# An expert layer's closing norm: half of the last scatter's sums read from PSUM banks that TensorE has filled with H

## The chip, the core and the metric

The kernel runs on one core of one Trainium2 chip. The core has five engines with instruction streams of their own that wait for each other by semaphores: TensorE (PE, matrix products; its weight loads are listed as PEld), VectorE (DVE), ScalarE (ACT), GpSimd (POOL) and SyncE (SP, which here issues DMAs). TensorE writes into PSUM, eight banks of 128 x 512 float32; DVE and ACT read the banks, POOL does not. Everything is float32. The metric is the device time of one execution in microseconds (us); the kernel before takes 1896.12 us as the median of 3 runs (1895.49 to 1898.88).

## The reference

A trunk of four residual layers over 256 tokens of width 1024. Each has a token mixer (layers 0 and 3 gated DeltaNet, layer 1 differential attention, layer 2 gated MLP), a norm, a mixture of 16 experts, and a second norm, the closing norm of the expert layer:

```python
def layer_norm(x, g, b):
    mu = jnp.mean(xf, -1, keepdims=True)
    var = jnp.mean(jnp.square(xf - mu), -1, keepdims=True)
    return ((xf - mu) * lax.rsqrt(var + EPS) * g + b)

for i in range(DEPTH):
    ...                                            # y = the layer's mixer of h
    h = layer_norm(DN_ALPHA * h + y, ln_mix_g[i], ln_mix_b[i])
    m = grouped_moe(h, ...)                        # top 2 of 16 experts for each token
    h = layer_norm(DN_ALPHA * h + m, ln_ffn_g[i], ln_ffn_b[i])
return h
```

## The kernel before

The 256 tokens are two halves (tt = 0 and 1) of 128 partitions. H holds the residual stream, 128 x 2 x 1024, already multiplied by DN_ALPHA. A mixer does not read H: it reads HT, the normalised tokens turned so that features lie on partitions, eight chunks of 128 features (k = 0 to 7).

An expert layer (`experts`) walks through eight pairs of experts. For each pair TensorE multiplies up, turns, multiplies down (`down`, L2072), ACT copies the two results into `y_` (L1011), and a **scatter** (L2098) multiplies `y_` by a selection matrix and so spreads the rows back over the tokens: four matmuls 128x512 into banks 4, 5 (tokens of tt = 0, features 0-511 and 512-1023) and 6, 7 (tt = 1). The scatter of a pair runs inside the next pair; only the last pair's scatter stands alone, at the end of the layer. DVE adds each bank to H (`scattered`, L1508). In the last scatter it also takes the batch statistics of each 512 columns right after the addition (`block_stats`, L1068).

Then comes the closing norm, `layer_norm`: DVE merges the statistics of both halves (`aggregate`, L1075), ACT takes a square root (L751), DVE refines it to 1/sqrt with four tiny operations that wait for each other (`root`, L1085 to L1089), and normalises H in place in four pieces of 128x512 (`normalise`, L1102). TensorE transposes each piece as it comes (`ht_chunks`, L1684), 16 transposes of 128x128 into banks 0 to 7, bank k holding chunk k of both halves. ACT (even k, L732) and DVE (odd k, L1062) write the chunks with gain and bias to HT, and the next mixer's first matmuls (L1693, or L1701 in layer 2) follow on TensorE behind the transposes. In the last layer there is no transpose: DVE applies gain and bias in two operations a half (L1111, L1113) and SP sends each half to the output.

What sets the order around the change: each engine runs its own program in order; `drained[b]` counts the readings that freed bank b, `filled[b]` its fillings, `xhat_ready` the normalised pieces, `var_ready` and `rstd_ready` the exchange with ACT. While the norm runs, POOL scales the freshly loaded gain and bias rows gB and bB (L608, L609), which ACT has fetched by two DMAs (L962, L963), and then forms the next residual in H (L626). SP keeps loading weights into six ring slots as TensorE frees them.

## Time and profile before

| what | value |
|---|---|
| median of 3 runs | 1896.12 us |
| profiled execution, its own time | 1899.83 us |
| its span | 1897.9 us |
| PE busy | 1732.2 us, 91% of the span |
| DVE busy | 684.4 us, 36% |
| ACT busy | 455.2 us, 24% |
| POOL busy | 148.5 us, 8% |
| mean granted TensorE clock | 0.961 of full speed |

PE is busy nine tenths of the span, so what matters are the stretches in which it is not. The busy share says nothing about them; the views that list who waited for whom, and the instructions in order of time, do. A time in the rows is counted from the start of the span. A row of the order-of-time view merges neighbours of one line: start, time from the first start to the last end, engine, line, operation, tiles and shapes, count, and in brackets the idle time before it and what ended that.

### The profile page before, as it was taken

What the parts mean: (1) busy time and instruction counts of PE and PEld (TensorE: products, weight loads), DVE (VectorE), ACT (ScalarE), POOL (GpSimd) and SP (SyncE); (2) the same over time, 40 slices, a digit from 0 to 9 for tenths busy, and PEclk for the clock granted to TensorE, in tenths of its full rate; (3) what the DMA queues carried; (4) which work ended last, traced back from release to release, by engine and by line L of the source; (5) the groups of instructions that cost most, each with busy time, mean ns of one, the idle gap of its engine ahead of it and who ended that gap; (6) DMA issues with size and microseconds to landing.
All of it is one profiled execution on the core that took longest, in us unless ns stands there. A gap on an engine that the chain in (4) does not pass through costs nothing. (4 is left out here: it accounts for less than half of the span.)

```text
span 1897.9 us, 24245 instructions
## 1 busy us (share of the span) xinstructions
PE 1732.2 (91%) x9138; PEld 896.1 (47%) x9138; DVE 684.4 (36%) x1403; ACT 455.2 (24%) x894; POOL 148.5 (8%) x113
## 2 busy tenths in 40 slices
PE   8998979998898888889899998999989998899996
PEld 7866643333574443333344544333358767433332
DVE  3344462221415562222312226222144435542223
ACT  2674211111214111111211101111123934111111
POOL 1024100000300100000020100000030131100000
PEclk9999989999999889999999998999999999899998
DMA  9521069999932369679964327899983220589994
GB/s 336 186 108 46 27 268 403 426 425 425 339 144 108 126 269 382 251 313 424 405 236 162 126 115 329 327 424 425 423 304 140 109 90 2 200 351 427 425 426 191
DMA packets 86426, 505.08 MB, mean 266 GB/s; under 512 B 8515, under 2 KB 16756, under 8 KB 59388
## 3 DMA queue, kind: packets, MB, share of 16 engines
q1 hardware_dynamic: 75248, 488.65, 64.0%
q10 hardware_dynamic: 11020, 14.07, 2.2%
q8 instruction: 130, 2.13, 0.4%
q14 instruction: 28, 0.23, 0.0%
HBM read 501.64 MB, written 1.06 MB: 265 GB/s over the span
## 5 line engine op out<-in xcount | busy, mean ns | idle before, releaser
L2028 PE MATMUL bank<-ring,work 128*64 128x512 f32 x1280 | 371.5, 603 | 21.6 <-issue 21.6
L1543 DVE TENSOR_TENSOR work<-bank,work 64x512 f32<-64x512 f32 x64 | 67.9, 1061 | 525.0 <-ACT work L986 524.9
L1693 PE MATMUL bank<-HT,ring 128*128 128x256 f32 x1024 | 232.6, 387 | 0.0
L2028 PEld LDWEIGHTS bank<-ring,work 128*64 128x64 f32 x1280 | 119.5, 139 | 226.0 <-issue 225.5
L1693 PEld LDWEIGHTS bank<-HT,ring 128*128 128x128 f32 x1024 | 199.2, 195 | 37.4 <-issue 10.2
L2072 PE MATMUL bank<-ring,work 128*64 128x512 f32 x896 | 198.9, 595 | 0.0
L1701 PE MATMUL bank<-ring,HT 128*128 128x512 f32 x448 | 198.3, 602 | 0.0
L2028 PE MATMUL bank<-work 128*64 128x512 f32 x320 | 145.1, 603 | 0.0
L986 ACT ACTIVATE work<-bank 64x512 f32<-64x512 f32 x64 | 37.6, 588 | 437.3 <-PE bank L2028 437.3
L2028 PE MATMUL bank<-early_slot,work 128*64 128x512 f32 x320 | 140.7, 592 | 1.1 <-issue 1.1
L1701 PEld LDWEIGHTS bank<-ring,HT 128*128 128x128 f32 x448 | 85.7, 194 | 104.1 <-issue 104.1
L2098 PE MATMUL bank<-work 128*128 128x512 f32 x256 | 120.0, 612 | 6.0 <-ACT work L1011 6.0
L1011 ACT ACTIVATE work<-bank 64x512 f32<-64x512 f32 x128 | 75.6, 591 | 174.0 <-PE bank L2072 173.3
L2072 PEld LDWEIGHTS bank<-ring,work 128*64 128x64 f32 x896 | 62.2, 137 | 115.8 <-issue 114.2
L608 POOL TENSOR_SCALAR gB<-gB 128x1024 f32<-128x1024 f32 x7 | 20.2, 2882 | 1194.9 <-DMA bB<-in_ln_ffn_b 869.4
L1178 DVE SCALAR_TENSOR_TENSOR work<-bank,convcols,work 128x255 f32<-128x255 f32 x144 | 69.2, 481 | 103.4 <-ACT work L797 99.9
L1508 DVE TENSOR_TENSOR H<-bank,H 128x512 f32<-128x512 f32 x128 | 83.9, 686 | 46.0 <-PE bank L2098 44.0
L1726 PE MATMUL bank<-ring,work 128*128 128x512 f32 x192 | 84.5, 598 | 0.0
L2098 PEld LDWEIGHTS bank<-work 128*128 128x128 f32 x256 | 46.6, 192 | 58.4 <-issue 56.6
L2028 PEld LDWEIGHTS bank<-early_slot,work 128*64 128x64 f32 x320 | 43.5, 137 | 55.6 <-issue 55.6
L2108 PE MATMUL bank<-HT,work 128*128 128x512 f32 x128 | 55.9, 594 | 2.0 <-issue 2.0
L2028 PE MATMUL bank<-HT,work 128*64 128x512 f32 x128 | 57.5, 592 | 0.0
(311 smaller groups left out, 1822.7 us busy)
## 6 DMA issues: line engine op xcount, KB each, us to landing
ring<-in_e_w SPq DMA_DIRECT2D x136, 2048.0 KB, 15.6
early_slot<-in_e_w SPq DMA_DIRECT2D x20, 2048.0 KB, 17.3
work<-in_e_w SPq DMA_DIRECT2D x20, 2048.0 KB, 18.4
ring<-in_a_w_in SPq DMA_DIRECT2D x15, 2048.0 KB, 19.7
work<-in_e_w SPq DMA_DIRECT2D x16, 1024.0 KB, 12.4
HT<-in_e_w SPq DMA_DIRECT2D x16, 1024.0 KB, 15.0
ring<-in_c_w_in SPq DMA_DIRECT2D x8, 2048.0 KB, 21.5
ring<-in_b_w_in SPq DMA_DIRECT2D x6, 2048.0 KB, 25.6
```

What stands on the lines that cost most here:

```text
L986: a(sil[j][CAP:, :], bank[b][0:CAP, :], ACT.Silu).then_inc(silu_h, 1)
L1011: ins = a(y_[CAP * j:CAP * (j + 1), nh * 512:(nh + 1) * 512], bank[b][nh * CAP:(nh + 1) * CAP, :], ACT.Copy)
L1178: ins = v.scalar_tensor_tensor(dst[:, back:SEQ], ps[:, 0:SEQ - back], convcols[:, j, col:col + 1], dst[:, back:SEQ], ALU.mult, ALU.add)
L1508: v.tensor_tensor(part(b), bank[b][:, :], part(b), ALU.add).then_inc(drained[b], 1)
L1543: v.tensor_tensor(by_m(h_[j]), bank[b][CAP:, :], sil[j][CAP:, :], ALU.mult).then_inc(drained[b], 1)
L1693: ins = mm(dst[:, 0:SEQ], wt[:, k, n * P:(n + 1) * P], HT[:, k, :], start=k == 0, stop=k == KC - 1)
L1701: ins = mm(dst[:, :], HT[:, k, tt * P:(tt + 1) * P], wt[:, k, :], start=k == 0, stop=k == KC - 1)
L1726: ins = mm(ps[:, :], turned(h, tt), wts[nh][:, h, :], start=h == 0, stop=h == HEADS - 1)
L2028: ins = mm(bank[b][lo:lo + CAP, :], x[:, k, :], wt[k], start=k == 0, stop=k == KC - 1, skip_group_check=True)
L2072: ins = mm(bank[b][nh * CAP:(nh + 1) * CAP, :], h[:, m, :], w2[m][:, nh * 512:(nh + 1) * 512], start=m == 0, stop=m == 3, skip_group_check ...
L2098: mm(bank[b][:, :], selgT[:, tt * P:(tt + 1) * P], y_[:, nh * 512:(nh + 1) * 512], start=True, stop=True).then_inc(filled[b], 1)
L2108: ins = mm(ps[:, :], XH[:, tt, k * P:(k + 1) * P], sel_all[:, tt, :], start=tt == 0, stop=tt == TT - 1)
```

## The change

Three things. First, before the last scatter TensorE multiplies the identity by H's second half into banks 6 and 7 (`bring_h`), and the last scatter's matmuls for tt = 1 add to what is there instead of overwriting it. So banks 6 and 7 then hold H + m for tt = 1. Second, DVE no longer adds these two banks to H: it takes their statistics from the bank and normalises from the bank into H; the addition for tt = 0 stays. The bank is freed by the normalisation. Third, each half has an aggregate, a square root on ACT and a root of its own, and `ht_chunks` issues the transposes in another order, since bank 6 and 7 stay occupied until tt = 1 is normalised: chunks 0 to 5 of both halves, then 6 and 7 of both.

```diff
             def layer_norm(phase):
-                rstd(2)
+                i = phase // 2 - 1
+                first = at[("moe", i)]
+                def bank_stats(tt, nh):
+                    b = 4 + 2 * tt + nh
+                    dve.wait_ge(filled[b], first[b] + E // 2)
+                    if tt == 0:
+                        dve.wait_ge(drained[b], first[b] + E // 2 - 1)
+                        sl = H[:, 0, nh * 512:(nh + 1) * 512]
+                        v.tensor_tensor(sl, bank[b][:, :], sl, ALU.add).then_inc(drained[b], 1)
+                        dve.wait_ge(drained[b], first[b] + E // 2)
+                        block_stats(H, 0, nh)
+                    else:
+                        own.then(v.bn_stats(stats[:, tt, 6 * nh:6 * nh + 6], bank[b][:, :]))
+                bank_stats(0, 0)
+                bank_stats(0, 1)
+                aggregate((0,), 2)
+                bank_stats(1, 0)
+                root((0,))
+                bank_stats(1, 1)
+                aggregate((1,), 2)
                 if phase == last_phase:
                     dve.wait_ge(rows_in, 32 * len(phases))
                     for tt in range(TT):
-                        own.then(v.scalar_tensor_tensor(H[:, tt, :], H[:, tt, :], mv[:, tt, 0:1], gB[:, :], ALU.subtract, ALU.mult))
+                        if tt:
+                            root((tt,))
+                        for nh in range(2):
+                            c = slice(nh * 512, (nh + 1) * 512)
+                            src = bank[6 + nh][:, :] if tt else H[:, tt, c]
+                            own.then(v.scalar_tensor_tensor(H[:, tt, c], src, mv[:, tt, 0:1], gB[:, c], ALU.subtract, ALU.mult))
                         own.wait()
                         v.scalar_tensor_tensor(H[:, tt, :], H[:, tt, :], rs[:, 3, tt:tt + 1], bB[:, :], ALU.mult, ALU.add).then_inc(h_ready, 1)
                     return
-                for tt in range(TT):
-                    normalise(phase, tt)
+                normalise(phase, 0)
+                root((1,))
+                normalise(phase, 1)
...
             def normalise(phase, tt):
...
+                    elif tt:
+                        src, ready = bank[6 + kh][:, :], drained[6 + kh]
...
             def ht_chunks(phase):        # TensorE
+                if phase and phase % 2 == 0:
+                    i = phase // 2 - 1
+                    for tt, ks in ((0, range(6)), (1, range(6)), (0, (6, 7)), (1, (6, 7))):
+                        for k in ks:
...
+                            ins = tr(bank[k][:, tt * P:(tt + 1) * P], H[:, tt, k * P:(k + 1) * P], ident)
...
+                def bring_h(tt):
+                    for nh in range(2):
+                        b = 4 + 2 * tt + nh
+                        pe.wait_ge(drained[b], E // 2 - 1 + first[b])
+                        mm(bank[b][:, :], ident, H[:, tt, nh * 512:(nh + 1) * 512], start=True, stop=False, skip_group_check=True)
...
                 for it in range(E // 2):
                     pair(it, it == 0)
-                scatter(E // 2 - 1)
+                bring_h(1)
+                scatter(E // 2 - 1, onto_h=(1,))
```

The additions and statistics of the last scatter, which `scattered(E // 2 - 1, True)` did, are now `bank_stats`. ACT's `ln_rstd` takes two square roots instead of one, and the counts on `xhat_ready` are adapted.

On DVE, from the third bank of the last scatter to the last normalised piece of layer 0, there stands before (H is the residual, stats and mv the statistics, rs the reciprocal root):

```order
L1508 TENSOR_TENSOR H<-bank,H 128x512 [waits filled6,drained6]
L1068 BN_STATS stats<-H 128x6 [waits drained6]
L1508 TENSOR_TENSOR H<-bank,H 128x512 [waits filled7,drained7]
L1068 BN_STATS stats<-H 128x6 [waits drained7]
L1075 BN_AGGR mv<-stats 128x2 [waits v_chain]
L1075 BN_AGGR mv<-stats 128x2
L1085 RECIPROCAL rs<-rs 128x2 [waits rstd_ready]
L1087 SCALAR_TENSOR_TENSOR rs<-mv,rs 128x2 [waits v_chain]
L1088 SCALAR_TENSOR_TENSOR rs<-rs 128x2 [waits v_chain]
L1089 SCALAR_TENSOR_TENSOR rs<-rs 128x2 [waits v_chain]
L1102 TENSOR_SCALAR H<-H,mv,rs 128x512 [waits v_chain]
L1102 TENSOR_SCALAR H<-H,mv,rs 128x512 x3
```

After it, the same stretch of DVE's program, behind the additions and statistics of banks 4 and 5:

```order
L1075 BN_AGGR mv<-stats 128x2 [waits v_chain]
L1122 BN_STATS stats<-bank 128x6 [waits filled6]
L1085 RECIPROCAL rs<-rs 128x1 [waits rstd_ready]
L1087 SCALAR_TENSOR_TENSOR rs<-mv,rs 128x1 [waits v_chain]
L1088 SCALAR_TENSOR_TENSOR rs<-rs 128x1 [waits v_chain]
L1089 SCALAR_TENSOR_TENSOR rs<-rs 128x1 [waits v_chain]
L1122 BN_STATS stats<-bank 128x6 [waits filled7,v_chain]
L1075 BN_AGGR mv<-stats 128x2 [waits v_chain]
```

and behind these rows:

```order
L1105 TENSOR_SCALAR H<-H,mv,rs 128x512 x2
L1085 RECIPROCAL rs<-rs 128x1 [waits rstd_ready]
L1087 SCALAR_TENSOR_TENSOR rs<-mv,rs 128x1 [waits v_chain]
L1088 SCALAR_TENSOR_TENSOR rs<-rs 128x1 [waits v_chain]
L1089 SCALAR_TENSOR_TENSOR rs<-rs 128x1 [waits v_chain]
L1105 TENSOR_SCALAR H<-bank,mv,rs 128x512 [waits v_chain]
L1105 TENSOR_SCALAR H<-bank,mv,rs 128x512
```

Two additions are gone, a second chain of four tiny operations has come, the first half is normalised before the second half's root, and the second half's statistics and normalisation read a bank.

On TensorE, from the last `down` of layer 0 (its weights lie in the ring) to the transposes, there stands after the change:

```order
L2112 MATMUL bank<-ring,work 64x512 x7
L2130 MATMUL bank<-H,consts_sb 128x512 [waits drained6]
L2130 MATMUL bank<-H,consts_sb 128x512 [waits drained7]
L2145 MATMUL bank<-work 128x512 [waits drained3,drained2,drained4,sel_ready,baton]
L2145 MATMUL bank<-work 128x512 [waits drained5]
L2145 MATMUL bank<-work 128x512 [waits drained6]
L2145 MATMUL bank<-work 128x512 [waits drained7]
```

Before, the scatter follows on the `down` directly. The two new matmuls wait only for banks 6 and 7, which the scatter inside the last pair used, and not for the copies of `y_` that the scatter waits for (drained2, drained3).

## Rows read from the trace of the kernel before

**Rows 1.** Who waited for whom on PE: total us, times, longest us.

```profile
PE bank L1684 <- DVE H L1102: 17.5, 3, 5.9
```

**Rows 2.** Order of time, all engines, layer 0's tail, 484 to 504 us.

```profile
484.71 3.60 PE L2072 MATMUL bank<-ring,work 128*64 128x512 f32 x16
...
489.80 3.67 PE L2098 MATMUL bank<-work 128*128 128x512 f32 x8 [1.49 <-ACT work L1011]
...
491.00 0.69 DVE L1508 TENSOR_TENSOR H<-bank,H 128x512 f32<-128x512 f32 x1 [7.92 <-PE bank L2098]
...
493.05 0.69 DVE L1068 BATCH_NORM_STATS2 stats<-H 128x6 f32<-128x512 f32 x1
...
495.69 0.69 DVE L1068 BATCH_NORM_STATS2 stats<-H 128x6 f32<-128x512 f32 x1
496.41 0.28 DVE L1075 BATCH_NORM_AGGREGATE mv<-stats 128x2 f32<-128x12 f32 x2
...
497.11 2.91 POOL L608 TENSOR_SCALAR gB<-gB 128x1024 f32<-128x1024 f32 x1 [260.39 <-DMA bB<-in_ln_ffn_b]
...
497.32 0.84 DVE L1087 SCALAR_TENSOR_TENSOR rs<-mv,rs 128x2 f32<-128x2 f32 x1
...
498.58 3.34 DVE L1102 TENSOR_SCALAR H<-H,mv,rs 128x512 f32<-128x512 f32 x4
...
499.99 2.93 POOL L609 TENSOR_SCALAR bB<-bB 128x1024 f32<-128x1024 f32 x1
...
501.52 1.57 PEld L1684 LDWEIGHTS bank<-consts_sb,H 128*128 128x128 f32 x8 [0.45 <-DVE H L1102]
...
502.25 1.90 DVE L1062 TENSOR_SCALAR HT<-bank,lncols 128x256 f32<-128x256 f32 x4 [0.33 <-PE bank L1684]
503.07 12.06 PEld L1693 LDWEIGHTS bank<-HT,ring 128*128 128x128 f32 x51
```

**Rows 3.** The same, second and fourth of the four normalisations, each by itself.

```profile
499.04 1.26 DVE L1102 TENSOR_SCALAR H<-H,mv,rs 128x512 f32<-128x512 f32 x1
...
501.39 0.53 DVE L1102 TENSOR_SCALAR H<-H,mv,rs 128x512 f32<-128x512 f32 x1
```

**Rows 4.** Order of time, layer 0's mixer norm, one half by itself, 231 to 245 us.

```profile
231.31 0.16 DVE L1085 RECIPROCAL rs<-rs 128x1 f32<-128x1 f32 x1 [0.42 <-ACT rs L751]
...
232.10 1.98 DVE L1102 TENSOR_SCALAR work<-H,mv,rs 128x512 f32<-128x512 f32 x2
...
243.88 0.86 PEld L1684 LDWEIGHTS bank<-consts_sb,work 128*128 128x128 f32 x8 [1.78 <-issue]
```

**Rows 5.** Single lines: count, min/median/max ns, first and last start, form.

```profile
L1573 DVE TENSOR_SCALAR work<-bank,lncols x16: 810/810/811, 281.1 to 1683.6; 128x512 f32<-128x512 f32 x16
...
L1062 DVE TENSOR_SCALAR HT<-bank,lncols x28: 534/537/545, 247.3 to 1640.9; 128x256 f32<-128x256 f32 x28
...
L1102 DVE TENSOR_SCALAR H<-H,mv,rs x12: 534/896/1256, 498.6 to 1402.5; 128x512 f32<-128x512 f32 x12
```

**Rows 6.** The last layer's tail: order of time, and a row from DMA issues.

```profile
1880.83 0.45 ACTq L963 DMA_DIRECT2D bB<-in_ln_ffn_b  x1
...
1882.87 0.69 DVE L1508 TENSOR_TENSOR H<-bank,H 128x512 f32<-128x512 f32 x1 [7.92 <-PE bank L2098]
...
1889.77 1.28 DVE L1111 SCALAR_TENSOR_TENSOR H<-H,mv,gB 128x1024 f32<-128x1024 f32 x1
...
1893.61 1.28 DVE L1113 SCALAR_TENSOR_TENSOR H<-H,rs,bB 128x1024 f32<-128x1024 f32 x1
...
bB<-in_ln_ffn_b ACTq DMA_DIRECT2D x1, 512.0 KB, 5.0
```

**Rows 7.** Stretches of layer 0's tail: us, busy by engine, PE clock, DMA share, GB/s.

```profile
493.60:498.60 5.00, 0.00 (x0) 0.00 (x0) 4.33 (x12) 0.29 (x1) 1.49 (x1) 1.00 1.03 393
498.70:505.40 6.70, 6.07 (x21) 4.88 (x22) 6.37 (x9) 3.21 (x5) 5.95 (x3) 0.50 1.07 371
505.50:510.00 4.50, 4.50 (x23) 3.96 (x22) 2.74 (x4) 0.59 (x2) 4.42 (x3) 1.00 1.07 364
```

More of the change, by code:

```diff
@@ L1042, in _ @@
                     rows_load(2 * i + 2, 0, i)
-                    ln_rstd()
+                    ln_rstd(TT)
                 if 1 in kinds[i + 1:i + 2]:
@@ L1098, in normalise @@
                     dst = src = H[:, tt, kh * 512:(kh + 1) * 512]
+                    ready = xhat_ready
                     if phase % 2:
@@ L1508, in scattered @@
                         v.tensor_tensor(part(b), bank[b][:, :], part(b), ALU.add).then_inc(drained[b], 1)
-                        if final:
-                            dve.wait_ge(drained[b], first[b] + E // 2)
-                            block_stats(H, (b - 4) // 2, (b - 4) % 2)
                 def pair(it, lead):
@@ L1581, in pair @@
                     if not lead:
-                        scattered(it - 1, False)
+                        scattered(it - 1)
                     blocks = TT * P // Q
@@ L2083, in experts, with scatter @@
                 wait_copy(pe, "rank", i)
-                def scatter(s, last_wait=None):
+                def bring_h(tt):
[3 more added lines that the diff above has]
+                        mm(bank[b][:, :], ident, H[:, tt, nh * 512:(nh + 1) * 512], start=True, stop=False, skip_group_check=True)
+                def scatter(s, last_wait=None, onto_h=()):
                     steps = pe.snap(steps_done)
@@ L2097, in scatter @@
                                 last_wait(3, 1)
-                            mm(bank[b][:, :], selgT[:, tt * P:(tt + 1) * P], y_[:, nh * 512:(nh + 1) * 512], start=True, stop=True).then_inc(filled[b], 1)
+                            mm(bank[b][:, :], selgT[:, tt * P:(tt + 1) * P], y_[:, nh * 512:(nh + 1) * 512], start=tt not in onto_h, stop=True,
+                               skip_group_check=tt in onto_h).then_inc(filled[b], 1)
                 def compact():
```

18 lines of the change are left out of this document (13 added, 5 removed).

## The prediction, made before the changed kernel was run

> **What bounds the kernel now.** PE is the engine that ends last nearly everywhere, so I read who PE waited for first, and then the instructions in order of time around the largest wait that this change touches. The reader is to see in [rows 1] that PE waited three times, 5.9 us at the longest, for the normalised pieces of H: once after each of the expert layers 0, 1 and 2. In [rows 2] the first of these tails lies open. PE ends its last down product at 484.71 + 3.60 = 488.31, starts the scatter at 489.80, and from 491.00 on DVE works alone: four additions with statistics, merging, the root, four normalisations, the last of which ends at 501.39 + 0.53 = 501.92 [rows 3]. That is 10.92 us from the first addition to the last piece. PE's first weight load for the mixer is at 503.07. The tail is thus bound by DVE up to 501.5 and by PE's transposes for the rest. The other two tails repeat it (the twelve normalisations of [rows 5] are three tails of four). After the fourth layer the tail ends in the output instead [rows 6].
>
> Everything behind a tail moves with it: the weights of the mixer that follows are there when PE comes (503.07 follows on the transposes without a wait), and later loads go into slots that PE frees. So I count a microsecond saved in a tail as a microsecond of the whole.
>
> **TensorE's two new matmuls.** Each is a 128x512 product; the scatter's four are 8 records in 3.67 us, the last some 0.60 long, so (3.67 - 0.60) / 7 = 0.44 us a record, two records a product [rows 2]. Two products are 4 x 0.44 = 1.75 us. What hides them is PE's wait of 1.49 us for ACT's copies [rows 2]. The 16 records of the down product start 0.2 us apart (3.60 - 0.60 over 15), so the last starts at 487.72 and the new products can begin at 487.9 to 488.15, and end their turn at 489.7 to 489.9, with a weight load of up to 0.2 us behind. Against 489.80 the scatter is late by 0 to 0.3 us; I take 0.2. Nothing else is queued behind them that anyone waits for. If the cover is gone altogether, they cost 1.75 + 0.3 = 2.05 us a layer, and that is the upper end. The wait for banks 6 and 7 that they carry was fulfilled in the last pair, microseconds earlier.
>
> **DVE in the three tails with a mixer behind them**, counted from the first addition. Both additions and statistics of tt = 0 stay: the second statistics start at 2.05 (493.05 - 491.00), and merging begins 0.72 later, as at 495.69 and 496.41: 2.77. One merge is half of 0.28: the statistics of bank 6 start at 2.91. No statistics read from a bank in this trace; additions that do take the same 0.69 as statistics from H, so I take 0.69, of which 0.08 lies beside the next (the normalisations at 498.58 and 499.04 are 0.46 apart, 0.08 less than the 0.53 of an undisturbed one): 3.52. By then ACT's root is back: the exchange cost 0.42 of idle time when DVE had nothing else to do [rows 4], now the statistics hide it. The four tiny operations take 232.10 - 231.31 = 0.79 [rows 4]: 4.31. Statistics of bank 7 and merging 0.72 + 0.14: 5.17. Two normalisations from H, 0.46 each: 6.09. The second root, 0.79: 6.88. Two normalisations from banks.
>
> For these the nearest rows are L1573, from a bank, the same shape and two per-partition operands, 0.810 us in all 16 cases, and L1102 from H, 0.534 undisturbed [rows 5]. I take 0.81 (0.73 to the next).
>
> The Trainium skill has the rule to this, in "VectorE: DVE Perf Modes", section "Why PSUM operands drop a tier": a float32 operation with one tensor input goes twice as fast from SBUF as from PSUM, because PSUM has one read port for DVE. The trace agrees (0.534 against 0.810), and it speaks against this change: 6 halves x 0.28 = 1.7 us of the gain go back; were it not so the sum below would be 6.7 instead of 5.0.
>
> Now POOL. It starts its scaling at 497.11, when the rows have landed, 6.11 after the first addition, and that does not move. In this tail DVE's second tiny operation then took 0.84 instead of under 0.20, and two of the four normalisations some 1.26 instead of 0.53 [rows 2, 3]. After the change POOL's start falls at 5.9 of DVE's (later by 0.2) count, into the first half's last normalisation and the second root. I charge one such stall, 0.67 us, and none on the two normalisations from banks: the four chunks at 502.25, read from banks, began while POOL's second scaling (499.99 + 2.93) ran, and the 28 cases of that line lie within 0.011 us of each other [rows 2, 5]. The ends: no stall at all (0.67 better a tail), or the bank reads stalled as the H reads were, 2 x 0.72 = 1.45 worse.
>
> The Trainium skill, "GPSIMD Engine Reference", section "Key points", says that POOL shares its SBUF interfaces with DVE and contends with DVE instructions in a 2-port mode or with two SBUF inputs. By that rule a normalisation that reads a bank is never held up; the trace agrees as far as L1062 goes, and the sum by the rule is mine.
>
> So the last piece is ready at 6.88 + 0.67 + 0.73 + 0.81 = 9.09 instead of 10.92, and 0.2 later for the scatter: 1.63 us gained.
>
> **The transposes.** Before, eight weight loads of tt = 1 run in a row, 1.57 us or 0.196 each, and the mixer's load follows 1.15 after the last piece [rows 2]. After, ten transposes stand behind the second half's first piece (chunks 0 to 3, 4 and 5, and 6 and 7 of both halves), six of them behind the last. From 8.36 on 10 x 0.196 and 0.05 make 10.37, that is 1.28 after the last piece: 0.12 lost. This is at the lower clock level; at the upper one eight loads took 0.86 [rows 4], and six would end 0.7 after the last piece, 0.45 better than before. I take the lower one: PE had no work from 493.6 to 498.6, and 498.7 to 505.4 then ran at a granted 0.50, which is 1.2 GHz, before it rose to 2.4 GHz [rows 7]. After the change PE still stands idle for some 3.3 us (scatter's end to the first piece at 5.17 + 0.53) and then has short bursts. Net for one such tail: 1.63 - 0.12 = 1.51 us, three of them 4.53.
>
> **The last tail.** Before: 1882.87 to 1893.61 + 1.28 = 12.02 us [rows 6]. After: 5.17 as above; the gain and bias rows have landed by 1880.83 + 5.0, 3.0 in this count, so nothing waits. The operation of 1.28 for 1024 columns becomes two of 512; 256 columns cost 0.81 - 0.537 = 0.273 [rows 5], so one is 1.28 - 0.55 = 0.74 (0.66 to the next, 0.77 with a wait): 6.60. Then 1.21, the root 0.79, again 0.66 + 0.77, and 1.28: 11.31. Less 0.2 for the scatter: 0.51 us gained, a third of what the others gain, because the split and the second root stand in DVE's chain here too.
>
> **Sum:** 4.53 + 0.51 = 5.04 us. The profiled execution took 1899.83 (span 1897.9), so 1894.8 in its terms; it is 3.7 above the median of the runs, and on the median the forecast is 1896.12 - 5.04 = 1891.1. ACT's second square root (0.29) waits for DVE and is waited for under the first half's normalisations, so it costs nothing; uncovered it would be 0.42 a tail, 1.7 in all. What is late next in a tail is the same DVE chain, now 9.3 long, then PE's transposes.
>
> **Rivals.**
> 1. *Half of it is given back* (no change measurable). Either POOL stalls the reads from banks as well: 3 x 1.45 = 4.35 back, 1895.4. Or the lower clock ends when it ended before, at 505.4: the mixer starts 1.5 us earlier but at half speed, 3 x 0.75 = 2.3 back, 1893.3. Or the new matmuls have no cover: 4 x 1.85 = 7.4 back, 1898.5. For it: all three tails ran into the low level; against it: the L1062 rows, and PE's idle 1.49 us.
> 2. *More than forecast.* No POOL stall: 2.0 more, 1889.1. Or the clock stays up, as PE idles 3.3 instead of 5.8 us: the stretch 503.07 to 505.4 gains half its 2.3 us, and the transposes 0.57: 3 x 1.75 = 5.2 more, 1885.8. Against it: all three idle stretches before were followed by the low level, and the work after the first piece is thin.
> 3. *Slower*: the low clock lasts longer into the mixer, because PE's transposes now come in bursts with a pause, and dense work starts within the low stretch. Price: half of the extra time, in each of three tails. From 3.4 us extra a tail it eats the whole gain, from 5.9 us extra it makes the kernel slower by over 0.2%; as long again as the 6.7 us now, it costs 3 x (3.35 - 1.51) - 0.51 = 5.0 over before: 1901.1. For it: the low level did last beyond the start of dense work; against it: 2.4 us later it was gone.
>
> That the change does not do what it says (the second half still added) is excluded by the order of DVE's instructions.
>
> **How the numbers follow.** About 0.2%, 3.8 us, is what a measurement of this kernel can tell from no change. Forecast as worked out (3.8 to 6.5 us gained): 0.45. Rival 2: 0.14. Rival 1: 0.30. Rival 3: 0.11. So faster 0.58, with a little of the forecast's lower edge left to no change; same 0.31; slower 0.11. The likeliest is 1891.1. The range runs from the clock that stays up, 1886, to where rival 1 ends without loss and rival 3 begins, 1896.6; beyond lie the uncovered matmuls and a longer low clock.
>
> **What would show it.** In the profile of the changed kernel: the scatter's wait behind the new matmuls is under 0.1 us and the scatter starts 1.5 to 1.8 us after the down product's end; from the first addition to the last piece 9.1 (8.4 to 10.5) instead of 10.92 us; PE's wait for the first piece 3.3 instead of 5.9 us; normalisations from banks at 0.81, undisturbed; from the down product's first record to the mixer's first load 503.07 - 484.71 = 18.36 becomes about 16.9; from the last layer's first addition to its last operation's end 11.3 instead of 12.0. It is wrong if that piece of 18.36 does not shorten by over 1 us, or if it does and the low clock in the mixers takes it back.

## The result, and the profile after

The changed kernel takes 1884.9 us as the median of 7 runs (1879.85 to 1889.8), the kernel before in the same comparison 1896.12 (1893.74 to 1904.01): a ratio of 0.9939, with a 95% interval of 0.992 to 0.9958. That is 11.2 us less, where 5.0 were forecast, and 1.1 us below the low end of the range. The profiled execution took 1879.85 us (span 1877.7, mean granted clock 0.966) and is the lowest of the seven, while the profiled one of before lies 3.7 above its median. The two traces are thus 20 us apart, of which nearly half is the spread of runs. What follows counts stretches that repeat in several traces, and takes the size of a whole from the medians.

Who PE waited for, in the changed kernel (total us, times, longest us). The first row answers to [rows 1]:

```profile
PE bank L1712 <- DVE H L1105: 12.4, 6, 3.1
```

The reader is to see 12.4 instead of 17.5 us, and 3.1 instead of 5.9 for the longest: six waits now, one for the first half's and one for the second half's pieces in each of three tails.

Layer 0's tail in order of time answers to [rows 2, 3]:

```profile
485.41 1.98 PE L2130 MATMUL bank<-H,consts_sb 128*128 128x512 f32 x4
...
486.13 0.59 ACT L1011 ACTIVATE work<-bank 64x512 f32<-64x512 f32 x1
...
487.23 3.60 PE L2145 MATMUL bank<-work 128*128 128x512 f32 x8
...
488.29 0.69 DVE L1118 TENSOR_TENSOR H<-bank,H 128x512 f32<-128x512 f32 x1 [8.04 <-PE bank L2145]
...
491.19 0.65 DVE L1122 BATCH_NORM_STATS2 stats<-bank 128x6 f32<-128x512 f32 x1
...
493.37 0.95 DVE L1105 TENSOR_SCALAR H<-H,mv,rs 128x512 f32<-128x512 f32 x2
...
493.92 1.54 PE L1712 MATMUL bank<-consts_sb,H 128*128 128x128 f32 x6 [3.09 <-DVE H L1105]
494.24 0.16 DVE L1085 RECIPROCAL rs<-rs 128x1 f32<-128x1 f32 x1
494.24 2.77 POOL L608 TENSOR_SCALAR gB<-gB 128x1024 f32<-128x1024 f32 x1 [259.99 <-DMA bB<-in_ln_ffn_b]
494.43 0.86 DVE L1087 SCALAR_TENSOR_TENSOR rs<-mv,rs 128x1 f32<-128x1 f32 x1
495.33 0.16 DVE L1088 SCALAR_TENSOR_TENSOR rs<-rs 128x1 f32<-128x1 f32 x1
...
495.71 1.53 DVE L1105 TENSOR_SCALAR H<-bank,mv,rs 128x512 f32<-128x512 f32 x2
...
498.56 7.63 PEld L1733 LDWEIGHTS bank<-HT,ring 128*128 128x128 f32 x33
```

The two new products (four records) start as the down product ends. ACT's copies of `y_`, for which the scatter also waits, end at 486.13 + 0.59 = 486.72; the scatter follows on the new products at 487.23. DVE's chain from the first addition to the last piece is 495.71 + 1.53 - 488.29 = 8.95 us. POOL starts together with the second root (494.24), and the root's second tiny operation takes 0.86 instead of 0.16; the normalisations that read banks, which run wholly beside POOL, take none of it. The normalisations by themselves answer to [rows 5]:

```profile
L1105 DVE TENSOR_SCALAR H<-H,mv,rs x6: 493/519/544, 493.4 to 1381.2; 128x512 f32<-128x512 f32 x6
L1105 DVE TENSOR_SCALAR H<-bank,mv,rs x6: 801/806/810, 495.7 to 1383.8; 128x512 f32<-128x512 f32 x6
```

In layer 1 the gain and bias rows landed later after the first addition (6.81 us instead of 5.95), POOL met only the normalisations from banks, and nothing was held up:

```profile
927.09 0.69 DVE L1118 TENSOR_TENSOR H<-bank,H 128x512 f32<-128x512 f32 x1 [8.04 <-PE bank L2145]
...
933.61 0.16 DVE L1089 SCALAR_TENSOR_TENSOR rs<-rs 128x1 f32<-128x1 f32 x1
933.81 1.53 DVE L1105 TENSOR_SCALAR H<-bank,mv,rs 128x512 f32<-128x512 f32 x2
...
933.90 2.77 POOL L608 TENSOR_SCALAR gB<-gB 128x1024 f32<-128x1024 f32 x1 [289.28 <-DMA bB<-in_ln_ffn_b]
```

The chain is 8.25 us there. The last layer's tail answers to [rows 6]; from the first addition to the last end it takes 1873.32 + 1.28 - 1863.42 = 11.18 us:

```profile
1863.42 0.69 DVE L1118 TENSOR_TENSOR H<-bank,H 128x512 f32<-128x512 f32 x1 [8.04 <-PE bank L2145]
...
1868.50 1.36 DVE L1140 SCALAR_TENSOR_TENSOR H<-H,mv,gB 128x512 f32<-128x512 f32 x2
...
1871.88 1.41 DVE L1140 SCALAR_TENSOR_TENSOR H<-bank,mv,gB 128x512 f32<-128x512 f32 x2
1873.32 1.28 DVE L1142 SCALAR_TENSOR_TENSOR H<-H,rs,bB 128x1024 f32<-128x1024 f32 x1
```

TensorE's clock by stretches of layer 0's tail (us, busy by engine, PE clock, DMA share, GB/s) answers to [rows 7]: half again (1.2 GHz), and full from about 499.8 on.

```profile
494.00:500.00 6.00, 4.88 (x20) 4.27 (x21) 5.50 (x13) 2.66 (x5) 5.67 (x3) 0.51 1.06 377
500.00:503.00 3.00, 3.00 (x16) 2.64 (x15) 1.51 (x3) 0.91 (x3) 3.00 (x2) 1.00 1.07 361
```

So far this is the forecast. The surprise lies elsewhere, in layer 1's experts. In front of `turn`, the short transposes behind each pair's up products, PE of before stood still six times; of the changed kernel three times. Between the up products and `turn` stands a branch that jumps over an extra pass for crowded experts, which in most pairs does not run. Before (total us, times, longest us):

```profile
PE bank L2036 <- issue: 13.7, 6, 3.6
```

After:

```profile
PE bank L2076 <- issue: 5.9, 3, 2.2
```

The longest, in order of time of before, with the clock of the stretches behind it:

```profile
732.85 0.40 PE L2036 MATMUL bank<-consts_sb,work 64*128 64x64 f32 x4 [3.60 <-issue]
...
733.18 5.40 PE L2098 MATMUL bank<-work 128*128 128x512 f32 x8
```

```profile
732.90:734.00 1.10, 1.10 (x6) 0.70 (x6) 0.00 (x0) 0.38 (x1) 0.00 (x0) 1.00 1.01 432
734.00:737.00 3.00, 3.00 (x5) 1.29 (x4) 1.38 (x2) 0.00 (x0) 0.00 (x0) 0.53 1.01 421
```

The same place in the changed kernel:

```profile
714.80 6.61 PE L2068 MATMUL bank<-ring,work 128*64 128x512 f32 x30
721.34 0.46 PE L2076 MATMUL bank<-consts_sb,work 64*128 64x64 f32 x4
```

No data and no engine ended the 3.60 us ("issue"). The clock stayed full for some 1.1 us behind them and was 0.53 for the next 3 us, so that the scatter's 8 records took 5.40 us, where they take 3.60 elsewhere. In the changed kernel there is no gap there.

The six of before stand in pairs 0, 1 and 2 of layer 1 (1.93, 3.60 and 2.16 us), in pairs 1 and 4 of layer 2 (2.23 and 2.25) and in pair 3 of layer 3 (1.55). In pair 2 of layer 1 and pair 1 of layer 2 the extra pass runs, and these two are in all fourteen traces of this document, 2.15 to 2.43 us long. The other four are gone in the changed kernel, which has one of 1.55 us in pair 0 of layer 2 instead.

The stages, worked out from TensorE's records of each profiled execution (us; an expert stage is from the layer's first router product to the start of its last `down` record, a tail from there to the mixer's first product, the last tail to the end of the span):

| kernel | tails 0, 1, 2 | last tail | experts of layer 1 | experts, all four | span |
|---|---|---|---|---|---|
| before | 15.57, 15.54, 15.65 | 18.36 | 277.06 | 1004.5 | 1897.9 |
| after | 13.88, 13.18, 13.85 | 17.63 | 268.03 | 996.1 | 1877.7 |
| difference | -1.69, -2.36, -1.80 | -0.73 | -9.03 | -8.4 | -20.3 |

The tails give 6.58 us; the forecast had 5.04 for them. Layer 1's expert stage, in which the change touches nothing, gives 9.0: its two stalls are 5.5 of it, and most of the rest is a lower clock (0.53 from 734 to 737, 0.71 in pair 3 from 820 to 825). The remaining 5.3 of the 20.3 us lie in the start and the mixers, 828.3 and 823.0 in sum; there the other traces scatter as widely, 825.6 to 829.7 with PE's code as in before and 822.5 to 832.1 in the others.

### The profile page after: what moved, and what is told of

It reads as the page before. It is cut to its first block and busy times, and to the rows that moved or that the text cites. A ratio compares the mean times of both kernels' runs of the same rounds, so it can differ in the third digit from the quotient of the medians.

```text
span 1877.7 us, 24298 instructions
## 1 busy us (share of the span) xinstructions
PE 1730.9 (92%) x9154; PEld 894.8 (48%) x9154; DVE 674.8 (36%) x1413; ACT 457.1 (24%) x898; POOL 148.1 (8%) x113
## 5 line engine op out<-in xcount | busy, mean ns | idle before, releaser
L1733 PE MATMUL bank<-HT,ring 128*128 128x256 f32 x1024 | 228.7, 383 | 0.6 <-DMA ring<-in_a_w_in 0.6
L1538 DVE TENSOR_TENSOR H<-bank,H 128x512 f32<-128x512 f32 x112 | 72.4, 686 | 5.4 <-PE bank L2145 3.4
L1766 PEld LDWEIGHTS bank<-ring,work 128*128 128x128 f32 x192 | 36.3, 192 | 44.0 <-issue 44.0
## 6 DMA issues: line engine op xcount, KB each, us to landing
work<-in_e_w SPq DMA_DIRECT2D x16, 1024.0 KB, 13.2
ring<-in_c_w_in SPq DMA_DIRECT2D x8, 2048.0 KB, 22.7
```

What stands on the lines that cost most here:

```text
L1538: v.tensor_tensor(part(b), bank[b][:, :], part(b), ALU.add).then_inc(drained[b], 1)
L1733: ins = mm(dst[:, 0:SEQ], wt[:, k, n * P:(n + 1) * P], HT[:, k, :], start=k == 0, stop=k == KC - 1)
L1766: ins = mm(ps[:, :], turned(h, tt), wts[nh][:, h, :], start=h == 0, stop=h == HEADS - 1)
```

## The experiments

Twelve kernels in three groups, each against the kernel before on the same chip. Medians of before in the three groups were 1898.1, 1896.02 and 1896.59; the ratios carry the comparison (given with their 95% intervals), and differences between kernels of different groups are taken from the ratios. Two accounts stood at first: that the tails give all of it, with the rest noise or some part of the edit undervalued (A); and that an earlier start of what follows shortens the expert stage (B). A third, that PE's instructions behind the edit lie elsewhere in its program (C), came from the first four of these runs and the two traces before them.

**The kernel before again, and the changed kernel again** (no edit).

> The kernel before, unchanged: its time against itself, and a second profile of its stages. In the two profiles at hand the tails (from the last down product's last record to the mixer's first product) shrank by 1.7, 2.4 and 1.8 us and the last tail by 0.7, 6.6 us in all, but the expert stage of layer 1 alone by 9.0 (277.1 to 268.0), though nothing in it was changed. Theory A (only the tails count; what lies between them scatters from run to run): time within 0.2% of before, tails again 15.5 to 15.7 and 18.4, and the expert stage of layer 1 anywhere from 265 to 278. Theory B (the earlier start of a mixer makes the following expert stage shorter, by fetching its weights with a larger lead): tails the same, the expert stage of layer 1 at 275 to 279 again.

Measured: 1895.95 us (1891.12 to 1899.12), 0.9987 [0.997, 1.0005]; tails 15.35, 15.51, 15.53 and 18.36, layer 1's experts 277.84. So no change at all came out as 2.5 us faster, with an interval from 0.9 slower to 5.7 faster; the small effects below have to be read beside that.

> The changed kernel, unchanged: a second profile of it and its time in the same runs as the others. Theory A: 0.35% faster than before (6.6 us), tails at 13.9, 13.2 to 13.9, 13.9 and 17.6, the expert stage of layer 1 anywhere from 265 to 278. Theory B: 0.6% faster (11 us or more), the expert stage of layer 1 at 266 to 270 again.

Measured: 1883.38 (1877.12 to 1886.39), 0.9934 [0.9911, 0.9958]; tails 13.86, 13.18, 13.91 and 17.63, layer 1's experts 267.95. Both the tails and layer 1's stage repeat to within 0.8 us; the 9 us are no noise of one trace.

**The split alone**: each half merged and rooted by itself, but all four banks added to H as before, nothing new on PE.

```diff
+                            if b == 5:
+                                aggregate((0,), 2)
+                            if b == 6:
+                                root((0,))
+                            if b == 7:
+                                aggregate((1,), 2)
...
-                rstd(2)
...
+                root((1,))
```

> The kernel before, with only the second part: each half of the tokens has its own merge, root on ACT and root on DVE, the first half is normalised before the second half's root; all four banks are still added to H, TensorE brings no H, transposes in the old order. DVE's chain by the measured pieces: second statistics end at 2.77, merge 0.13, add and statistics 1.3, root 0.79, add and statistics 1.44, merge 0.13, two normalisations 0.92, root 0.79: 8.3, POOL's stalls 0.7 to 2.1, two normalisations 1.0: 10.0 to 11.4 against 10.9. Theory A: tails change by -0.9 to +0.5 us, the whole by -3 to +2 us, no change that can be measured. Theory B, with a tail that is 0.5 shorter: as small. If the split were what the gain comes from: 5 us or more faster.

Measured: 1895.07, 1.0001 [0.9976, 1.0025]; tails 14.39, 15.38, 14.11 and 18.71, layer 1's experts 276.55. The split takes 2.5 us from the tails together, more in layers 0 and 2 (1.18 and 1.54) than the 0.9 expected at most, and no measurable time from the whole. Layer 0's tail is 1.2 us shorter and layer 1's experts start earlier, yet they take 276.55: against B.

**The banks alone**: `bring_h` and the reads from banks 6 and 7, with one merge and one root for both halves (the split undone).

```diff
-                ln_rstd(TT)
+                ln_rstd()
...
-                aggregate((0,), 2)
                 bank_stats(1, 0)
-                root((0,))
                 bank_stats(1, 1)
-                aggregate((1,), 2)
+                rstd(2)
...
-                root((1,))
```

> The changed kernel without the split: TensorE brings H into banks 6 and 7, statistics and normalisation of the second half read the banks, but one merge, one root on ACT and one root on DVE serve both halves, as before. DVE's chain: the statistics of bank 7 end at 4.0, two merges 0.28, exchange with ACT 0.43, root 0.8: 5.5, four normalisations 0.46 x 2 + 0.73 + 0.81: 7.9, with one or two stalls by POOL 8.6 to 9.3; the changed kernel has 8.95 with one stall and 8.25 with none. So the split should be worth nothing: tails equal to the changed kernel's within 0.5 us, time within 0.15% of it (theory A: 5 to 8 us below before; theory B: 9 to 14). If the split is worth half the gain: 3 us below before.

Measured: 1886.73 (1882.27 to 1887.99), 0.9945 [0.9924, 0.9965]; tails 12.70, 12.92, 13.61 and 17.29, layer 1's experts 267.83. Without the split every tail is shorter than with it, 2.0 us in all; in the time no difference shows (0.9945 against 0.9939). DVE of this kernel in layer 0:

```profile
491.58 0.69 DVE L1118 TENSOR_TENSOR H<-bank,H 128x512 f32<-128x512 f32 x1 [8.04 <-PE bank L2140]
...
496.25 0.17 DVE L1085 RECIPROCAL rs<-rs 128x2 f32<-128x2 f32 x1 [0.43 <-ACT rs L751]
...
497.96 1.52 DVE L1105 TENSOR_SCALAR H<-bank,mv,rs 128x512 f32<-128x512 f32 x2
```

The chain is 7.90 us against 8.25 of the undisturbed one with the split: the split hides ACT's answer (0.43 of idle) and pays for it with a second root (0.79).

**The tails made longer**: the changed kernel with three more statistics of 128x512 in DVE's chain, their result unused.

```diff
                 bank_stats(0, 1)
+                for _ in range(3):
+                    own.link(v.bn_stats(stats[:, 0, 12:18], H[:, 0, 0:512]))
                 aggregate((0,), 2)
```

> The changed kernel with three further statistics operations in DVE's chain behind those of bank 5, 0.72 us each, results not used: each tail is 2.2 us longer, 16.0, 15.3, 16.0 and 19.8 us, that is longer than before the change; TensorE's program is that of the changed kernel. Theory C: layer 1's expert stage stays at 268, and the time is the changed kernel's plus 4 x 2.17 = 8.7 us, about 1893, still some 3 to 5 us below before. Theory B: layer 1 back at 277, time 1900 or above.

Measured: 1901.29, 1.0036 [1.0015, 1.0057]; tails 17.35, 17.27, 17.35 and 19.76, layer 1's experts 267.84. Its tails are longer than those of before, and layer 1's stage is still the short one: B, which wanted 277 there, falls. The time, though, is where B had put it, 6.8 us above before [2.8 to 10.8] and not 3 to 5 below; the longer tails account for 6.6 of that, and a gain from the place of the code does not show in this run. The tails grew by 3.5 to 4.1 us rather than by three statistics, since the chain now runs into POOL's scaling (order of time, DVE of this kernel, layer 0; in the next fence POOL's row, then the normalisations from H by themselves):

```profile
499.28 0.88 DVE L1089 SCALAR_TENSOR_TENSOR rs<-rs 128x1 f32<-128x1 f32 x1
...
501.05 2.28 DVE L1105 TENSOR_SCALAR H<-H,mv,rs 128x512 f32<-128x512 f32 x2
```

```profile
499.10 2.78 POOL L608 TENSOR_SCALAR gB<-gB 128x1024 f32<-128x1024 f32 x1 [260.71 <-DMA bB<-in_ln_ffn_b]
```

```profile
L1105 DVE TENSOR_SCALAR H<-H,mv,rs x6: 910/1178/1248, 501.1 to 1396.4; 128x512 f32<-128x512 f32 x6
```

All tails together are 13.2 us longer than the changed kernel's, and by the ratios (1.0036 and 0.9939) the time is 18.4 us longer, uncertain by some 5: a microsecond of tail is worth about one of the whole, if not more.

**PE's program moved, and nothing else.** The change makes PE's program 12 instructions longer in each expert layer (the two products are 8, and 4 waits), so what follows stands 12, 24 and 36 instructions later in layers 1, 2 and 3. The next kernel gives the kernel before 24 waits that are long fulfilled, which the program holds as 12 instructions:

```diff
                 scatter(E // 2 - 1)
+                for _ in range(24):
+                    pe.wait_ge(ident_in, 16)
```

> The kernel before, with nothing but 24 further waits in TensorE's program at the end of each expert layer, all long fulfilled, which the program holds as 12 instructions; so TensorE's code of the expert stages of layers 1, 2 and 3 lies 12, 24 and 36 instructions later, as in the changed kernel. TensorE is idle there, so the tails stay at 15.5, 15.5 and 15.6 us and 18.4. Theory C (place of the code: idle times of TensorE in front of the turn, behind the branch over the pass for crowded experts, stand in fixed places, in all three profiles with the old code 1.9 and 2.5 to 3.6 us in layer 1's pairs 0 and 1 and 1.6 to 1.8 in layer 3's pair 3, and in all three with the new code only 1.4 to 2.3 in layer 2's pair 0): the stalls move as in the changed kernel, layer 1's expert stage 268 instead of 277 us, and the time falls by 4 to 8 us (0.2 to 0.4%) without any change in the norm. Theory B (the earlier start): 277 us again, time unchanged.

Measured: 1892.68, 0.998 [0.9963, 0.9998]; tails as before (15.53, 15.61, 15.36, 18.37), layer 1's experts 267.83. With waits that do nothing the kernel came out 3.8 us faster [0.4 to 7.0]; since the unchanged one came out 2.5 faster, the time by itself hardly shows it, but the stage does. The row of PE's waits in front of `turn`:

```profile
PE bank L2036 <- issue: 6.3, 3, 2.2
```

Six waits have become three, as in the changed kernel; but in front of the up products PE waited more in this trace, 28.2 us instead of 22.7 (rows of before, then of this kernel). Nine of the eleven waits of before end 0.09 to 0.26 us after a load of expert weights has landed, so there PE waits for weights, and what it gains ahead of them is given back: in pair 7 of layer 2 it waited 2.4 us in before and 4.6 in the changed kernel. That is a likely reason why a stage that is 9 us shorter is not 9 us in the whole:

```profile
PE bank L2028 <- issue: 22.7, 11, 2.9
```

```profile
PE bank L2028 <- issue: 28.2, 15, 3.4
```

**The reverse**: the changed kernel with code behind each expert layer that a branch always jumps over, as long as needed to bring the expert code of layers 1, 2 and 3 to 256, 512 and 768 instructions behind its place in before, whole blocks of 16384 bytes.

```diff
+                c0 = pe.value_load(counts[0:1, 0:1], min_val=0, max_val=SEQ)
+                with pe.If(c0 > SEQ - 1):
+                    for _ in range(58):
+                        mm(bank[4][:, 0:P], ident, ident, start=True, stop=True, skip_group_check=True)
+                    for _ in range(14):
+                        pe.wait_ge(ident_in, 16)
```

> The changed kernel with a piece of code at the end of each expert layer on TensorE that is jumped over and never runs, of such a length that the code of the expert stages of layers 1, 2 and 3 lies 256, 512 and 768 instructions of 64 bytes later than before the change, that is whole blocks of the 16384 bytes in which the trace shows code being fetched. Tails 13.9, 13.2 and 13.9, up to 2 us more for the jump. Theory C, if only the place within a block counts: the old stalls are back (1.9 and 3.6 us in layer 1's pairs 0 and 1, 1.7 in layer 3's pair 3), layer 1's expert stage 277, time 5 to 9 us above the changed kernel. Theory B: 268, time as changed.

Measured: 1887.49, 0.9954 [0.9936, 0.9971]; tails 13.18 three times and 17.63, layer 1's experts 274.19. The stalls of before are back at their places, in pairs 0 and 1 of layer 1 (and 1.42 us in pair 4 of layer 2, 2.19 in pair 3 of layer 3):

```profile
690.93 0.46 PE L2076 MATMUL bank<-consts_sb,work 64*128 64x64 f32 x4 [1.56 <-issue]
727.86 0.40 PE L2076 MATMUL bank<-consts_sb,work 64*128 64x64 f32 x4 [1.40 <-issue]
```

In layer 1 they are shorter than in before, and the stage of 274 us and a time 2.8 us above the changed kernel's, by the ratios, are less than the 277 and the 5 to 9 expected. With PE's code at its old place within a block, what is left is the tails' part: 7.95 us less tail than before, and 8.7 us less time [5.5 to 12.1].

**PE's program moved by 24, 48 and 72 instructions**: the changed kernel with the 24 waits.

> The changed kernel with the 12 instructions of fulfilled waits at the end of each expert layer: its code then lies 24, 48 and 72 instructions later than before the change. Tails as in the changed kernel. Theory C: stalls in front of the turns in yet other places, which I can't tell; the sum of them between 0 and 8 us, and the time moves with it, between 1880 and 1893. Theory B: as the changed kernel, 1883 to 1885.

Measured: 1887.93, 0.9968 [0.9954, 0.9982]; tails 13.84, 12.95, 13.90 and 17.64, layer 1's experts 267.98. Layer 1 is free of the stalls, but one of 1.36 us stands in pair 0 of layer 2, and new ones of 2.21 and 1.69 us in pairs 0 and 4 of layer 3. The place decides which pair is hit. By the ratios this kernel is 5.5 us slower than the changed one [some 1 to 10], from which it differs by idle waits alone.

**POOL out of the way.** POOL's scaling of gB and bB is put behind the transposes, in the kernel before, in the changed kernel and in the one with the banks alone:

```diff
+                if not which:
+                    for k in range(KC):
+                        wait_data(pool, "ht", phase, k)
                 own.then(pool.tensor_scalar(gB[:, :], gB[:, :], ALPHA, None, ALU.mult))
```

> The kernel before, with one thing moved: behind an expert layer POOL scales the gain and bias rows only after TensorE's transposes of the closing norm, so that it no longer works beside DVE's root and normalisations. The three stalls of DVE in a tail (0.67 and twice 0.72 us) should go: DVE's chain from the first addition to the last piece 8.8 instead of 10.9 us. The pieces then come every 0.46 us, while four transposes at the lower clock take 0.8, so TensorE's 16 transposes become the bound: the three tails 14.0 to 14.2 instead of 15.5, the last 18.4 as before, time 4.3 us (0.2%) below before. If the stalls have another cause than POOL: tails 15.5 and no change. The stalls in front of the turns stay in the old places (theory C).

Measured: 1895.16, 0.9996 [0.9972, 1.0021]; tails 14.15, 14.37, 14.37 and 18.36, layer 1's experts 274.27. All stalls on DVE are gone:

```profile
L1105 DVE TENSOR_SCALAR H<-H,mv,rs x12: 537/544/546, 497.4 to 1392.3; 128x512 f32<-128x512 f32 x12
```

The tails are 1.2 to 1.4 us shorter, 3.9 in all; of the 4.3 us of time expected the ratio shows 0.8, and its interval, 5.3 faster to 4.0 slower, does not exclude them.

> The changed kernel with the same move. In it one stall of 0.7 us was left in the tails of layers 0 and 2, in the second root, and none in layer 1's, where the rows landed later. So the tails should be 13.2 in all three and 17.6, that is 1.4 us in all below the changed kernel, less than a measurement can tell; no DVE operation in the tails above its usual duration. Theory C: expert stages as in the changed kernel.

Measured: 1884.37, 0.9938 [0.9918, 0.9959]; tails 13.18 three times and 17.62, layer 1's experts 267.82. The stall of layers 0 and 2 was worth 0.7 us each, as charged.

> The changed kernel without the split (one merge and one root for both halves) and with the move of POOL. The version without the split had 12.7, 12.9, 13.6 and 17.3 us of tail, with one stall of 0.8 in layer 2. So 12.7 to 12.9 in all three and 17.3: 2.8 to 3.5 us below the changed kernel's 58.5 in all, time 1880 to 1883. If the split were worth something once POOL is out of the way, it would be above the changed kernel with the move.

Measured: 1883.2, 0.992 [0.9888, 0.9951]; tails 12.70, 12.89, 12.70 and 17.29, layer 1's experts 267.87: the shortest tails of all.

**The same with PE's code placed**, by waits and jumped-over code, so that layer 1 stays where the changed kernel has it, layer 2 comes 256 and layer 3 292 instructions behind before's place.

```diff
+                if i == 1:
+                    c0 = pe.value_load(counts[0:1, 0:1], min_val=0, max_val=SEQ)
+                    with pe.If(c0 > SEQ - 1):
+                        for _ in range(55):
+                            mm(bank[4][:, 0:P], ident, ident, start=True, stop=True, skip_group_check=True)
+                        for _ in range(14):
+                            pe.wait_ge(ident_in, 16)
+                if i == 2:
+                    for _ in range(48):
+                        pe.wait_ge(ident_in, 16)
```

> The last one, with TensorE's code shifted by a jumped-over piece behind layer 1 and by fulfilled waits behind layer 2, so that against the kernel before it lies 12 instructions later in layer 1's expert stage, a whole block (256) in layer 2's and 292 in layer 3's. By the places seen so far no stall is left in front of a turn except where the pass for crowded experts ran: 1.4 to 2.3 us less in layer 2's pair 0 (and up to 1.7 where the clock then stays up). Time 2 to 4 us below the version without this shift, 1877 to 1881. If the place within a block does not decide it alone, stalls turn up elsewhere.

Measured: 1882.49 (1878.62 to 1886.03), 0.9926 [0.9899, 0.9952]; tails as the last, layer 1's experts 267.88. The stall in pair 0 of layer 2 is gone, but with layer 2's code back at its old place within a block the one of before is back in pair 4, 1.70 us, which the expectation had overlooked; the 2 to 4 us did not come (the ratio is no lower than the last one's). That either of the last two is better than the changed kernel is not shown: the intervals overlap.

## Why the prediction was wrong

**What failed.** The step is the one on TensorE's two new matmuls: "Against 489.80 the scatter is late by 0 to 0.3 us", with 2.05 us a layer as "the upper end", and "Nothing else is queued behind them that anyone waits for." It priced the two products by what they do when they run, and its other end was nothing; a gain was left out without a reason. What they also do is lengthen PE's program, and that moves every instruction behind them. The kernel before with 24 idle waits, which does only this, gained 3.8 us [0.4 to 7.0] and lost the two stalls of layer 1, and the fourteen traces fall into two clean groups: five with PE's expert code of layer 1 at its old place within a block (before, its repetition, the split alone, the jumped-over code, before with late POOL) have 274.2 to 277.8 us for that stage, the nine others 267.8 to 268.0, whatever their tails are. All four expert stages together take 998.7 to 1004.9 us in the five (mean 1002.7) and 993.9 to 999.4 in the nine (mean 996.9): over a quarter of layer 1's gain is given back in the other layers. The order of instructions showed the added ones; that the place of code has a price stood in rows of before that the prediction did not read: the waits in front of `turn` for "issue", 13.7 us, of which 9.3 moved.

**What was too small.** The tails, 5.04 forecast, gave 6.58, and 7.95 in the trace with the jumped-over code, in which POOL started 7.2 to 7.4 us after the first addition and held nothing up. Of the 1.5 between, 0.7 is the stall by POOL, charged in three tails, which layer 1 did not have; 0.2 is the last tail (0.73 instead of 0.51); the other 0.6 lies in three tails, 0.2 to 0.3 in each (in layer 0, 0.14 of it is a chain of 8.95 instead of 9.09).

**The sum.** 6.6 for the tails and 3.8 for the place of the code are 10.4 of the 11.2 measured [8.0 to 15.2]. The second term is the less certain. A line of least squares through the kernel before and the thirteen ratios of this document, on the sum of the tails and on whether layer 1's code lies at its old place, gives 1.13 us of time for a microsecond of tail (standard error 0.14) and 2.6 us for the place (1.1); that is an estimate, and by it the two terms are 7.4 and 2.6. The rest is below what these runs resolve.

**What was right.** The cover: the scatter starts 487.23 - 485.48 = 1.75 us after the down product's end, 1.5 to 1.8 forecast, and follows the new products without a wait. It is late by 0.13 us, if one counts from the start of the last down record (0.60 long) to DVE's first addition: 488.29 - 484.88 = 3.41 after, 491.00 - 487.72 = 3.28 before [rows 2]; 0.2 was charged. The statistics from banks, for which no row stood, took 0.65 to 0.70 against 0.69 assumed. The normalisations from banks took 797 to 810 ns, 810 forecast, and POOL held none of them up, in any of the six traces in which it scales at that time; one tiny operation was held up by 0.70, 0.67 charged. PE waited 3.09 us for the first piece, 3.3 forecast. The transposes and their last load ended 1.32 after the last piece (498.56 - 497.24), 1.28 forecast. The piece of 18.36 us, from the down product's first record to the mixer's first load, became 498.56 - (485.48 - 3.60) = 16.68, about 16.9 forecast; the last tail's chain 11.18, 11.3 forecast.

**The rivals.** Rival 1, that half is given back, did not come: no stall on bank reads, the cover in place, and the low clock did not end where it had ended before. Like before it lasted some 6.8 us (493.0 to 499.8, before 498.6 to 505.4), but the mixer ran 1.3 us in it (from 498.56) instead of 2.3 (from 503.07). In rival 2, one part came in one tail of three (no stall by POOL), the other did not: the clock fell to 1.2 GHz in the tail as before, although PE idled 3.1 instead of 5.9 us. Rival 3, a longer low clock, did not come either. None of the three had a mechanism outside the tails, and so the range ended 1.1 us too early.

**"A microsecond saved in a tail as a microsecond of the whole"** held within what the runs can tell: 7.95 of tail for 8.7 of time with PE's code at its old place, 13.2 of tail for some 18 with the longer chain. In the opposite direction stand the split alone, 2.5 of tail for none, and before with late POOL, 3.9 for 0.8; their intervals, over 4 us either way, do not exclude it. Outside the tails it did not hold: time gained in front of a wait for weights is given back there.

**The edit's own parts.** What shortens the tails is the half that stays in the banks: alone it has tails of 12.70 to 13.61. The split of the norm adds nothing to that; its second root costs more than the hidden exchange. The forecast had taken the change as a whole and weighed neither part against the other.

**What stays open.** What sets the moment at which a block of code is asked for (see the last section), and with it why the same place has 1.40 us in one kernel and 3.60 in another; why PE's waits in front of the up products vary between 19.6 and 28.2 us from trace to trace; how the gain divides between tails and place to better than some 3 us; and what spreads the runs of one kernel over 5 to 22 us.

## What to carry to other kernels

An edit that adds instructions to an engine with a long unrolled program moves all the code behind it; before such an edit is priced, read which waits of that engine are ended by "issue" behind a branch, give them a term of both signs, and repeat the measurement with harmless instructions of the same number in the kernel before. Then look whether a wait for data behind the stall swallows what is gained. Of an edit with several parts, run each alone: here one part shortened the tails and the other, beside it, lengthened them a little. A tail in which one engine works alone can be summed from single durations to within a few tenths of a microsecond, and neighbours on POOL belong into the sum with the time at which their data land, not at a fixed place.

## What the runs showed of the hardware

**Where PE's code lies decides whether it stalls.** The page's queue rows of the changed kernel list what the instruction streams fetched (packets, MB, share of 16 engines):

```profile
q8 instruction: 130, 2.13, 0.5%
```

That is 16.4 KB a packet. In before, one such block came in between 730.4 and 731.6, inside the gap of 3.60 us that ended at 732.85; the row of that stretch reads:

```profile
q8 instruction: 1, 0.02, 5.1%
```

In the changed kernel a block came between 716.5 and 719.5, ahead of the `turn` at 721.34, which did not wait. A row counts a block where it starts, and a block takes about 1 us; so the stretch of a gap can have no row though a block lands in it. For the `turn` at 693.71 of before, whose gap began at 691.78, the stretch 691.3 to 691.4 has the start, and its share (of 16 engines, over 0.1 us) makes 0.94 us; the next row is the same for 1295.6 to 1295.7, in front of the `turn` at 1298.23 (1.03 us), the last for 1755.7 to 1755.8, in front of that at 1758.28 (1.07 us):

```profile
q8 instruction: 1, 0.02, 58.8%
q8 instruction: 1, 0.02, 64.1%
q8 instruction: 1, 0.02, 66.8%
```

So all four of these stalls of before end 1.40 to 1.58 us after a block has landed, and the same holds for every stall of this kind: in the fourteen traces there are 31 without the extra pass, and each ends 1.24 to 1.59 us after the end of a block's transfer, while of the 844 turns that started without a wait nine lie so behind one. In pair 4 of layer 2 the stall is not even in front of `turn`: in each of the six traces that have it, it stands between the second and the third of the four transposes. A block under way is not enough for a stall; 261 of the 844 turns started while one was. The two stalls behind the extra pass end over 10 us after the last block (but for one of 2.43 us); a late block is not what they wait for. Shown is, then, that 12 instructions more or less move the stalls (1.4 to 3.6 us each) from one pair to another or remove them, and that they end at a fixed distance behind a block of code. Their length goes with the moment at which the block is asked for: 1.23 us after PE had stopped in the one of 3.60, 0.91 before in the one of 1.40 at the same place in the kernel with jumped-over code. The Trainium skill, "Runtime: NRT & Kernel Launch", section "Instruction fetch mechanics", says that instructions come in blocks of 16 KiB, which are 256 instructions, that crossing a boundary is mostly hidden, and that a taken branch to a block not yet there has to wait for it. The trace agrees on the block's size and, by these 31 stalls, on a wait for a late block; crossing was not hidden in four pairs of before that have no crowded pass, and in one of them no branch stands where PE waited.

**POOL holds up DVE, small operations as much as large.** Beside POOL's two scalings an operation of DVE on SBUF that was held up took some 0.7 us more: 0.86 or 0.88 instead of 0.16 for 128x1, up to 1.248 instead of 0.54 for 128x512; with the scalings moved away none did. Normalisations that read PSUM kept to 797 to 810 ns beside the same scalings, in the kernel with the longer chain too.

**A stall can cost more than it lasts.** Behind the 3.60 us without a product the granted clock was 1.00 for 1.1 us and then 0.53 for 3 us, and a scatter of 3.60 us took 5.40. Behind the 1.93 us before the `turn` at 693.71 it stayed at 1.00.
